# Decoder layer on eight cores: a new order of normalizing and adding tiles between the mixer's output product and the second FFN

## The diff under test

In pass one VectorE adds tile 1 to h before it writes tile 0's nT, and adds tile 2 before the first multiplication of the FFN's rows instead of behind the second. The statistics on TensorE and the factors and squares on ScalarE are put into the same order: tile 1's `post_stat` now stands behind the first chunk of tile 2 and tile 0's `pre_stat` behind the second; two of tile 1's four squares of h move into tile 2's chunks, the other two behind tile 2's factor, and tile 2's squares of h come behind the first SiLU instead of the second. Pass two's order stays.

```diff
@@ TensorE: out_tile
-                    if (ti, c) == (2, (1, 0)[p]):
+                    if (ti, c) == (2, 0):
                         post_stat(P, WO, 1)
-                    if (ti, c) == (2, p):
+                    if (ti, c) == (2, 1):
                         pre_stat(P, WO, 0)
@@ ScalarE: gate_up
-                    if ffn == 1 and n == (2, 1)[p]:
+                    if ffn == 1 and n == 1:
                         for i in range(4):
                             pre_square(P, WO, 2, i)
@@ ScalarE: mix_tile
-                if ti == 2 and p == 0:
-                    if c == 1:
-                        pre_rstd(P, WO, 0)
-                    if c == 2:
-                        post_rstd(P, WO, 1)
-                if ti == 2 and p == 1:
+                if ti == 2:
                     if c == 1:
                         post_rstd(P, WO, 1)
                     if c == 2:
                         pre_rstd(P, WO, 0)
+                if (p, ti) == (0, 2) and c >= 6:
+                    pre_square(P, WO, 1, c - 6)
+                if ti == 2 and p == 1:
                     if 3 <= c < 5:
...
             if ti == 2 and p == 0:
-                for i in range(4):
+                post_rstd(P, WO, 2)
+                for i in range(2, 4):
                     pre_square(P, WO, 1, i)
-                post_rstd(P, WO, 2)
                 pre_rstd(P, WO, 1)
@@ VectorE: gate_up
                 if p == 0:
                     pre_apply(P, WO, 1)
-                else:
-                    post_apply(P, WO, 2)
+                post_apply(P, WO, 2)
...
-                    if (p, ffn, n) == (0, 1, 2):
-                        post_apply(P, WO, 2)
@@ VectorE: dve_program
             post_apply(P, WO, 0)
-            if P.idx == 0:
-                pre_apply(P, WO, 0)
-                post_apply(P, WO, 1)
-            else:
-                post_apply(P, WO, 1)
-                pre_apply(P, WO, 0)
+            post_apply(P, WO, 1)
+            pre_apply(P, WO, 0)
+            if P.idx == 1:
                 pre_apply(P, WO, 1)
```

## What the kernel has to compute

```python
def rmsnorm(x, g):
    xf = x.astype(jnp.float32)
    y = xf * lax.rsqrt(jnp.mean(xf * xf, axis=-1, keepdims=True) + EPS)
    return (y * g.astype(jnp.float32)).astype(x.dtype)

def swiglu(x, w_gate, w_up, w_down):
    return (jax.nn.silu(x @ w_gate) * (x @ w_up)) @ w_down

def layer(x, ...):
    h = x + 0.5 * rmsnorm(swiglu(rmsnorm(x, ffn1_pre_g), ...), ffn1_post_g)
    n = rmsnorm(h, mix_pre_g)
    ...
    y = jnp.concatenate([rmsnorm(y_a, out_g_a), rmsnorm(y_b, out_g_b)], axis=-1) @ w_out
    h = h + rmsnorm(y, mix_post_g)                                   # the stage of the change
    h = h + 0.5 * rmsnorm(swiglu(rmsnorm(h, ffn2_pre_g), ...), ffn2_post_g)
    ...
```

## Baseline

| | before |
|---|---|
| time, median of 3 runs | 1355.85 us (1355.55 to 1455.48) |
| profiled execution, its own time | 1354.37 us |
| its span | 1353.0 us |
| TensorE (PE) busy | 1278.6 us, 94% |
| VectorE (DVE) busy | 815.0 us, 60% |
| ScalarE (ACT) busy | 634.4 us, 47% |
| chain that ended last, by engine | PE 74%, DVE 9%, ACT 7%, issue 5%, DMA 4% |
| mean granted TensorE clock of the core | 0.978 |

### One profiled run, no edit

One profiled execution on the slowest core, in us unless ns is written; L12 is line 12 of the kernel. 1 busy time (PEld: TensorE's weight loads), 2 busy tenths in 40 slices (PEclk: granted clock), 3 DMA queues, 4 the chain that ended last, 5 costly groups with the idle time before them and its releaser, 6 DMA issues.

```text
span 1353.0 us, 24610 instructions; the slowest of 8 cores (1348.7 to 1353.0 us)
## 1 busy us (share of the span) xinstructions
PE 1278.6 (94%) x7974; PEld 766.4 (57%) x7974; DVE 815.0 (60%) x1450; ACT 634.4 (47%) x1295; POOL 94.3 (7%) x185
## 2 busy tenths in 40 slices
PE   8999999999999999999988899999999999999993
PEld 6577765554555777756543344457446434444672
DVE  3577823577757877514457777406776667760666
ACT  3355525344474555432674344335446634442554
POOL 1000010010000000110000000100100000010000
PEclk9999999999999999999989899999999989999997
DMA  9475473474200543490822844652931035449011
GB/s 215 91 113 84 75 109 64 67 124 70 40 1 1 94 88 71 84 153 14 213 71 109 199 79 82 112 92 42 171 59 27 1 63 94 80 83 166 1 63 63
DMA packets 30842, 115.88 MB, mean 86 GB/s; under 512 B 3840, under 2 KB 6144, under 8 KB 29440
## 3 DMA queue, kind: packets, MB, share of 16 engines
q0 software_dynamic: 25296, 90.25, 40.3%
q1 hardware_dynamic: 5424, 24.07, 5.0%
HBM read 195.04 MB, written 9.51 MB: 151 GB/s over the span
## 4 chain that ended last, share of the span: by engine, by line
PE 74%; DVE 9%; ACT 7%; issue 5%; DMA 4%; POOL 0%; ACTq 0%; DVEq 0%; SPq 0%; POOLq 0%
PE ps L483 33%; PE ps L576 21%; PE ps L654 6%; PE ps L443 4%; PE ps L452 3%; DMA ring<-w 3%; DVE nT L1197 2%; PE ps L740 2%; DVE big L1200 2%; DVE z L1200 1%; PE ps L691 1%; DVE big L1197 1%; DMA h<-xT 1%; DVE h L1200 1%; ACT nT L935 1%
## 5 line engine op out<-in xcount | busy, mean ns | idle before, releaser
L576 PE MATMUL ps<-big,ring 128*128 128x384 bf16 (+2 forms) x2112 | 329.2, 318 | 2.8 <-DMA ring<-w 2.8
L576 PEld LDWEIGHTS ps<-big,ring 128*128 128x128 bf16 x2112 | 207.3, 98 | 123.3 <-issue 3.5
L483 PE MATMUL ps<-ring 128*128 128x288 bf16 (+1 forms) x1528 | 257.9, 321 | 0.0
L483 PE MATMUL ps<-nT,ring 128*128 128x288 bf16 (+1 forms) x1384 | 229.8, 317 | 4.6 <-DVE big L1200 3.5
L856 ACT ACTIVATE z<-ps 128x288 f32<-128x288 f32 (+1 forms) x312 | 147.5, 475 | 152.0 <-PE ps L483 94.0
L483 PEld LDWEIGHTS ps<-ring 128*128 128x128 bf16 x1528 | 149.5, 98 | 91.4
L1200 DVE TENSOR_TENSOR z<-ps,z 128x288 f32<-128x288 f32 (+1 forms) x312 | 159.6, 534 | 52.8 <-PE ps L483 32.1
L483 PEld LDWEIGHTS ps<-nT,ring 128*128 128x128 bf16 x1384 | 135.4, 98 | 83.1 <-issue 11.3
L1666 POOL DMA_DIRECT2D ring<-w x170 | 89.9, 536 | 1140.3 <-PE ps L483 422.3
L1200 DVE TENSOR_TENSOR nT<-nT 128x768 bf16<-128x768 bf16 (+2 forms) x54 | 28.5, 535 | 188.0 <-ACT nT L899 177.6
L899 ACT ACTIVATE nT<-ps 128x384 bf16<-128x384 f32 (+2 forms) x96 | 45.3, 472 | 179.2 <-PE ps L576 177.2
(11 more groups left out here) (115 smaller groups left out, 1111.9 us busy)
## 6 DMA issues: line engine op xcount, KB each, us to landing
ring<-w POOLq DMA_DIRECT2D x170, 512.0 KB, 9.4
y<-h SPq DMA_DIRECT2D x3, 1536.0 KB, 5.6
big<-xT SPq DMA_DIRECT2D x2, 2048.0 KB, 13.3
h<-xT SPq DMA_DIRECT2D x2, 2048.0 KB, 11.2
h<-xT SPq DMA_DIRECT2D x2, 1536.0 KB, 14.0
y<-h SPq DMA_DIRECT2D x1, 2048.0 KB, 8.1
h<-xT SPq DMA_DIRECT2D x2, 768.0 KB, 6.7
big<-pT POOLq DMA_DIRECT2D x2, 512.0 KB, 16.1
```

Of the source, the lines that this page charges most:

```text
L483: ins = pe.matmul(out, weight[:, m, 128 * k:128 * k + 128], tokens[:, k0 + k, :], start=(start and k == 0), stop=(k == 3), skip_group_chec ...
L576: return pe.matmul(outs[c][:, 0:w], lhs, rhs, start=(k == 0), stop=(k == nk - 1), skip_group_check=True)
```

## Expected

TensorE was taken to set the end, broken by short waits for statistics. Gains at the statistics against VectorE's later values and a missing bank left +5.5 us at the seventh row, giving 1361.3 us, range 1357.5 to 1366.

## Measured

The kernel now needs 0.51% more time.

The changed kernel took 1361.74 us (median of 20 runs, from 1358.94) against 1354.59 us of the kernel before (median of 20, from 1351.54). The ratio is 1.0051 with a 95% interval of 1.0038 to 1.0064: slower by 6.9 us (5.1 to 8.7), clear of the noise and well within 2%. Disturbed executions, up to 1523.39 us here and in the experiments, are in the medians and not in the ratios or the profiles.

What follows compares the result with a forecast made beforehand.

Steps and rivals of the forecast that it cites:

- The statistics would come earlier and the output product end 1.4 us sooner: First pass's output product: with tile 1's statistic first, TensorE waits only for the square at 390.98, ending near 402.1 us.
- That early finish would be lost: First FFN row: tile 0's `pre_apply` runs 402.6 to 407.0, so the first product ends near 407.2 instead of 405.0.
- Tile 1's `pre_apply` would end at 417.8 and the addition of tile 2 at 424.8: VectorE, second FFN's first rows: these end at 417.8 and 424.8 us, and only then comes the first FFN product.
- The fifth row would have no bank for 5 us: Second FFN: rows two to four end near 420.2; TensorE stands still for 5 us until VectorE's first product reads its bank.
- about 2 us would go to half speed: Second FFN, behind the fifth row's wait for a PSUM bank: matmuls at half speed cost some 2 us.
- The sum of +5.5 us: Seventh row's first product of the second FFN ends near 434.6 instead of 429.1 us, nearly all on the path.
- The strongest other way: Early finish holds, banks come free in time; 2.4 us at `pre_stat` and 4 us at tile 2's statistic gained: 1350 us.

## Looking back

### Why the prediction was right

Main cause of the measured loss: VectorE does additions to the residual, which TensorE waits for only much later, ahead of work that TensorE waits for now. The larger part is the third tile's addition ahead of the first FFN multiplications: moved alone, it made the stage from the output product to the seven products 4.3 us longer, with one wait of 5.66 us. The smaller part is tile 1's addition ahead of tile 0's normalized values: with the third tile's addition put back, 2.5 us stayed, and the trace shows the first gate product fed one matmul per 0.53 us by VectorE. Together 6.8 us of the 7.3 us by which the change made this stage longer; the whole kernel went from 1354.59 to 1361.74 us. The split is that of the stage: in whole runs the two kernels took 7.2 and 5.1 us more than the kernel before, and that gap is explained only in part.

- The statistics would come earlier and the output product end 1.4 us sooner, near 402.1 us. Held: the waits for tile 0's squares (2.1 us) gave way to one of 0.9 us for a square of tile 1, and the last 48 matmuls ran from 394.75 without a break, 1.3 us earlier in the stage than before.
- That early finish would be lost, since tile 0's values come after tile 1's addition (to 407.0 us). Held: `pre_apply` ran from 402.79 to 407.11, the first gate product, which had taken 1.46 us, was fed one matmul per 0.53 us until 407.5.
- Tile 1's `pre_apply` would end at 417.8 and the addition of tile 2 at 424.8. The order held, the times came about a microsecond later on the profiled core, whose stage began 0.34 us later: 419.26 and 426.2. The statistic behind the slow first product ran at half speed (2.69 us instead of 1.46; all or part of it, on six of the eight cores), which the sum did not have, and everything on VectorE hangs on it.
- The fifth row would have no bank for 5 us, and about 2 us would go to half speed. Held: 5.55 us, and two products of 2.72 and 1.99 us, 1.7 us more than at full speed. That a bank is what is missing was shown: with one multiplication put ahead of the addition, the wait moved to the sixth row's up product and shrank to 1.97 us, and the stage from 86.80 to 81.81 us.
- The sum of +5.5 us was too small: by the seventh row's first product the loss was 7.0 us (436.45 us; 429.13 before, plus the 0.34 us by which the stage began later). Of the 1.5 us missing, 1.1 came through the half-speed statistic above. Another 0.7 lie between the end of tile 2's addition (426.2) and the fifth row's gate product (426.91): the multiplication and the release of its bank, for which the sum left no room. The half-speed matmuls cost 0.3 us less than the 2 us counted. On top, the ninth row waited for tile 2's normalized values, which before had been nearly in time: its first product took 2.2 us against 1.45. The range held the time since it was wide enough for such additions.
- That 1361.3 us came within 0.5 us of the time measured is luck. The forecast added its 5.5 us to 1355.85 us, the median of three runs of the kernel before; over 20 runs that kernel took 1354.59 us, and the loss was 6.9 us. A start 1.3 us too high made up for most of a loss about 1.5 us too small.
- The strongest other way, all gains kept and the banks free in time, for 1350 us, failed where it was expected to: the early finish and the banks both hang on VectorE's order. The gains themselves are real, if smaller than the 2.4 us it counted for tile 0's squares (2.1 us in the trace): the 2.2 us wait ahead of tile 2's statistic did go. But the tile's addition, which had held it up, now holds up a bank, and there the wait is 5.55 us.

A rival explanation, ScalarE's new order of the last squares, was tested: with their old order put back, tile 1's statistic lost its wait and ran 0.75 us shorter, but the wait for the bank stayed (5.55 to 5.64 us) and the stage became only 0.2 us shorter. The other moves on ScalarE were not tested alone.

### What to carry to other kernels

Order a vector engine's work by who waits for it next: values that feed the matmuls first, instructions that free a PSUM bank second, residual additions whose reader is several products away last. With a ring of banks, count how many products the matmul engine can run before it comes back to a bank whose reader stands behind long work: here it was four rows, and one 0.55 us instruction put in front of a 7 us addition (with its squares one step later on ScalarE) was worth 5 us. A wait that disappears from the profile is not a gain until the next wait down the chain is looked at.

### What was not expected of the hardware

Whether a short wait brings half-speed matmuls differs from core to core for the same program. In the kernel before, all cores wait 2.2 us ahead of tile 2's statistic; behind it, core 1 and six others ran at the lower of the two levels (1.2 against 2.4 GHz) for a part of the stretch from 420 to 432 us, and core 2 did not. The granted clock of that stretch is in the column PEclk:

```profile
core 1: us, PE busy (x) PEld busy (x) DVE busy (x) ACT busy (x) POOL busy (x), PEclk, DMA share, GB/s
420.00:432.00 12.00, 9.82 (x51) 5.30 (x50) 7.48 (x13) 8.31 (x12) 0.00 (x0) 0.86 0.00 0
...
core 2: us, PE busy (x) PEld busy (x) DVE busy (x) ACT busy (x) POOL busy (x), PEclk, DMA share, GB/s
420.00:432.00 12.00, 9.32 (x55) 5.11 (x54) 8.38 (x16) 7.99 (x13) 0.00 (x0) 1.00 0.01 1
```

Core 2's stage was 78.70 us, core 1's 79.59. With the third tile's addition put back, the wait was 2.1 us on all cores, and from 424 to 434 us the granted clock was 0.83 on two cores and 1.00 on six. The Trainium skill, page "TensorE: Matmul & The Clock Gate", Part 1 (The HAM clock gate), says of the matmuls that run slowly at a kernel's start that their number varies from run to run of one kernel. The case's traces show such a variation behind waits in mid-kernel, from core to core. It is worth about a microsecond of a stage here, and two on the slowest core of the kernel with the squares put back (88.59 us against a median of 86.62): effects of that size need the median of the cores.
